# Two layers on one core: both heads' transposed probabilities copied out of PSUM by ScalarE

**Trace summary.** The page is one execution under the profiler, slowest core; times in us unless marked ns, Lnnn a source line. Parts: engine busy times, 40 slices in busy tenths (PEclk is TensorE's granted clock), DMA queues, the critical chain, the costliest instruction groups (busy, mean ns, idle before and its releaser), DMA issues.

```text
span 220.8 us, 3972 instructions
## 1 busy us (share of the span) xinstructions
PE 213.6 (97%) x1596; PEld 202.9 (92%) x1596; DVE 168.2 (76%) x230; ACT 140.0 (63%) x218; POOL 14.3 (6%) x38
## 2 busy tenths in 40 slices
PE   7999999999999999999999999999999999999990
PEld 3899999999999999999999999988999999998880
DVE  2897996989978999899777998869426879548433
ACT  5893997999895985715496907833028570185353
POOL 4587000000000000000000000000000000000000
PEclk9999999999999999999999999999999999999997
DMA  6999877740654299303499366480900640000005
GB/s 172 383 406 422 350 278 284 275 178 3 202 194 177 76 355 355 168 3 83 103 338 377 150 236 238 178 304 0 371 12 0 202 181 0 3 0 0 3 0 190
DMA packets 9505, 40.01 MB, mean 181 GB/s; under 512 B 1296, under 2 KB 2960, under 8 KB 5776
## 3 DMA queue, kind: packets, MB, share of 16 engines
q1 hardware_dynamic: 9200, 39.46, 48.7%
q10 hardware_dynamic: 288, 0.31, 0.4%
HBM read 37.66 MB, written 1.05 MB: 175 GB/s over the span
## 4 chain that ended last, share of the span: by engine, by line
PE 86%; DVE 8%; ACT 2%; issue 2%; POOL 0%; DVEq 0%; ACTq 0%; POOLq 0%
PE work L302 60%; PE acc L302 25%; DVE wlo L811 3%; DVE rot L979 1%; PE work L461 1%; ACT whi L552 1%; ACT xn L733 0%; ACT xn L725 0%; DVE xt L1069 0%; DVE tr L981 0%; DVE ti L981 0%; DVE hh L1005 0%; DVE work L990 0%; DVE ti L983 0%; DVE tr L983 0%
## 5 line engine op out<-in xcount | busy, mean ns | idle before, releaser
L302 PE MATMUL work<-hhi,whi 128*128 128x256 f32 x304 | 87.6, 288 | 0.0
L302 PE MATMUL work<-hlo,whi 128*128 128x256 f32 x304 | 84.9, 279 | 0.0
L302 PE MATMUL work<-hhi,wlo 128*128 128x256 f32 x304 | 84.9, 279 | 0.0
L811 DVE TENSOR_TENSOR wlo<-raw,whi 128x2048 fp32r<-128x2048 f32 (+2 forms) x35 | 70.9, 2043 | 6.5 <-ACT whi L552 5.8
L552 ACT ACTIVATE whi<-raw 128x2048 fp32r<-128x2048 f32 (+2 forms) x35 | 59.2, 1712 | 1.0 <-DMA raw<-w 0.8
L302 PEld LDWEIGHTS work<-hhi,wlo 128*128 128x128 f32 x304 | 57.6, 189 | 0.0
L302 PEld LDWEIGHTS work<-hhi,whi 128*128 128x128 f32 x304 | 57.2, 188 | 0.3
L302 PEld LDWEIGHTS work<-hlo,whi 128*128 128x128 f32 x304 | 57.2, 188 | 0.3
L715 ACT ACTIVATE ix<-work,rtok 128x256 f32<-128x256 f32 x8 | 3.4, 472 | 30.9 <-PE work L302 30.9
L302 PE MATMUL acc<-yhi,whi 128*128 128x256 f32 x64 | 18.0, 281 | 0.0
L302 PE MATMUL acc<-ylo,whi 128*128 128x256 f32 x64 | 18.0, 281 | 0.0
(11 more groups left out here) (116 smaller groups left out, 331.7 us busy)
## 6 DMA issues: line engine op xcount, KB each, us to landing
raw<-w SPq DMA_DIRECT2D x29, 1024.0 KB, 5.4
rr<-w_r SPq DMA_DIRECT2D x4, 512.0 KB, 5.5
raw<-first SPq DMA_DIRECT2D x7, 256.0 KB, 5.1
raw<-w SPq DMA_DIRECT2D x2, 512.0 KB, 6.5
xt<-sq SPq DMA_DIRECT2D x16, 64.0 KB, 2.0
xt<-first SPq DMA_DIRECT2D x3, 256.0 KB, 4.1
out_t<-xt SPq DMA_DIRECT2D x3, 256.0 KB, 2.3
sq<-g_last SPq DMA_DIRECT2D x1, 512.0 KB, 9.2
```

Source lines behind the costliest of these rows:

```text
L302: return pe.matmul(o, w_, x_, start=start, stop=stop, skip_group_check=True)
L811: tt(wlo[s][:, piece(n, c)], raw[n % NRAW][:, piece(n, c)], f(whi[s])[:, piece(n, c)], ALU.subtract)\
```

**Starting point.**

- median of 3 executions: 222.98 us (222.4 to 224.34)
- the profiled execution, its own time: 222.63 us
- its span, first to last instruction: 220.8 us
- outside the span: 1.83 us
- mean granted TensorE clock: 0.993 of full speed
- busy share of the span: PE, PEld, DVE, ACT, POOL: 97%, 92%, 76%, 63%, 6%

**Task.**

```
q, k, v, gate = split(rms_norm(x) @ w_in)          # 1024 -> 4 * 1024
q, k = rotary(q), rotary(k)                        # per head
s = q @ k.T * head_dim ** -0.5, causal             # 256 x 256 per head
p = softmax(s)
o = p @ v
x = x + (o * silu(gate)) @ w_out
```

**Change tried.** VectorE's copy of head 1 is dropped from its order, and ScalarE gets it, behind its copy of head 0 and ahead of the tanh, with a wait for the transposes of head 1. The two semaphores `pT_a` and `pT_v` become one, `pT_rdy`, that each copy raises by one; `pv(r)` waits for 2r + 2, and `value(r)`, which overwrites W[3], for 2r. Nothing that is computed changes.

```
@@ pv
-                pe.wait_ge(pT_a, r + 1)
-                pe.wait_ge(pT_v, r + 1)
+                pe.wait_ge(pT_rdy, 2 * r + 2)
@@ value
-                    pe.wait_ge(pT_v, r)
+                    pe.wait_ge(pT_rdy, 2 * r)
@@ ScalarE, round r
                 act.wait_ge(pT_done, 2 * r + 1)
                 if r:
                     act.wait_ge(o_done, r)
-                nc.scalar.activation(pT[:, 0:3 * P], W[1][:, 0:3 * P], ACT.Copy).then_inc(pT_a, 1)
+                nc.scalar.activation(pT[:, 0:3 * P], W[1][:, 0:3 * P], ACT.Copy).then_inc(pT_rdy, 1)
+                act.wait_ge(pT_done, 2 * r + 2)
+                nc.scalar.activation(pT[:, 3 * P:6 * P], W[3][:, 0:3 * P], ACT.Copy).then_inc(pT_rdy, 1)
                 gate_tanh(NR + r)
@@ VectorE, round r
-                dve.wait_ge(pT_done, 2 * r + 2)
-                nc.vector.tensor_copy(pT[:, 3 * P:6 * P], W[3][:, 0:3 * P]).then_inc(pT_v, 1)
                 silu(NR + r)
```

More of the change, by code:

```diff
@@ L167, in build @@
         s_done, masked, mx_rdy, nb_rdy, exp_rdy, rc_rdy = sems("s_done masked mx_rdy nb_rdy exp_rdy rc_rdy")
-        pr_rdy, pT_done, pT_a, pT_v, o_done = sems("pr_rdy pT_done pT_a pT_v o_done")
+        pr_rdy, pT_done, pT_rdy, o_done = sems("pr_rdy pT_done pT_rdy o_done")
         fin_done, ssq_rdy, bias2_rdy, rms2_rdy, rinv2_rdy = sems("fin_done ssq_rdy bias2_rdy rms2_rdy rinv2_rdy")
```

**Outcome.** Faster: a run takes 0.77% less time than it did.

The changed kernel takes 221.29 us (220.96 to 221.69, 7 runs) against 222.73 us (222.32 to 224.34, 7 runs) before: ratio 0.9923, 95% interval 0.990 to 0.9946. The profiled execution took 220.99 us with a span of 219.0 us, 1.8 us shorter than the span before. The forecast was 221.6 us and a gain of 1.1 to 1.4 us; by the medians it is 1.4 us, by the ratio 1.7 (1.2 to 2.2). The ratios of this document leave out executions more than 1.5% above the fastest of their kernel, three of the twelve of the last experiment.

A forecast was written before the change was run, and what follows sets the result against it. TensorE, 97% busy, was taken to bound the kernel, stalled at `pv` by VectorE's late copy. 222.63 - 1.14 = 221.49 us for the profiled execution, 221.84 from the median; forecast between them 221.6, range 220.3 to 223.2.

The forecast's parts named there:

- What bounds the kernel, and the stall that goes: TensorE, 97% busy, waits at `pv` in rounds 0 to 2 for VectorE's copy queued behind a 2.29 us chunk.
- The size of the stall term: Ahead of `pv`: stalls of 0.27, 0.67 and 0.20 us in rounds 0 to 2, none in round 3; sum 1.14.
- The cover of the new copy: ScalarE's copy of head 1 ends 1.3 us before `pv` is due in round 0, 1.4 in rounds 1 and 2.
- The step of 0.39 on ScalarE: On ScalarE, an instruction behind such a copy starts 0.39 us after it, so the tanh moves 0.39 later.
- the late tanh in round 3: Round 3: tanh ends at 201.58, after VectorE is free at 201.02; `silu` still starts about where it did.
- the 1.04: ScalarE's idle time ahead of rounding y in round 0, 1.70 us before, was to shrink to 1.04.
- What VectorE gives up: VectorE loses four copies of 0.55 us and waits for `pv` that much longer, bringing nothing beyond the stall.
- The joined semaphore at nothing: At `pv`, two semaphore waits become one, an instruction less for TensorE's sequencer; taken as 0.
- The spacing of the matmuls at nothing, with either sign: 256-column matmuls on TensorE, 0.113 or 0.118 apart, might be re-drawn; taken as 0, range -1.3 to +1.6 us.
- The rival with the spacing against the change: Quick matmul stretches behind `pv` turn slow, adding 1.6 us: 223.1 us; chance of ending slower than before 8%.
- one in which something takes the gain back: Something else, the tanh or VectorE's round 1 chain, holds `pv` at the old place: 222.0 to 222.6 us; chance 11%.
- late copies on ScalarE: ScalarE's serial copies make `pv` wait; no gain if the second slips by 1.3 to 1.4 us; chance 4%.

The follow-up runs named there:

- the last experiment: Changed kernel with the first layer's four gate products moved from between projections to inside the next one: 224.0 us, ratio 1.0024 to the kernel before.

**Why the prediction was right, and where it was off.**

**What bounds the kernel, and the stall that goes.** Right, and shown: the stalls go with the copy's place (moved up on VectorE: the same gain), come back in rounds 0 and 2 with an awaited idle instruction, and grow by a copy's step when one is put in front.

**The size of the stall term** was too small: 1.14 predicted. The parts of the table are 0.26, 0.73 to 0.75, and 0.40 for the first three intervals and at least 0.07 for the fourth, 1.47 together. I measured a stall by the start of `pv` alone and wrote that entering it costs nothing. A late `pv` also takes 1.30 from its start to the next projection's matmul, an unstalled one 1.22 or 1.23 (118.70 to 120.00 before, 118.74 to 119.96 after). That is 0.24 in three rounds. The row of the kernel before behind the earlier trace rows:

```profile
120.00 0.37 PE L302 MATMUL work<-hhi,whi 128*128 128x256 f32 x1
```

The last 0.1 is the wider spacing behind the second `pv` in both profiles of before.

**The cover of the new copy**: 1.3 us predicted for round 0 from the copy's end. With the 0.06 that a wait takes, it should be 1.24; found by idle copies, 1.21. The step of 0.39 on ScalarE and the late tanh in round 3 stand in the trace as worked out, and ahead of y 0.98 is left for the 1.04.

**What VectorE gives up**: its longer wait for `pv` was named as a sign, and it didn't come as such. Without the copy of 0.55 it waits 0.12 and 0.19 longer in rounds 0 and 2 and 0.28 less in round 1, 3.4 us in all as before, since `pv` comes earlier too. Nothing of the time hangs on it.

**The joined semaphore at nothing**: right for this change, for a reason that I didn't give. It is worth 0.05 to 0.09 at a `pv` that is late.

**The spacing of the matmuls at nothing, with either sign**: this step was wrong in one respect, and its size was rough. Of the 28 us that I counted as slow, some 23 are 256-column matmuls; the others have 512 columns, whose two distances lie closer together (0.229 and 0.233 us). I treated the kinds as a draw that the change could re-make for better or worse. In the profiles of the changed kernel and of its unstalled variants, 6 in all with the attempt on the gates, everything behind the mark takes 97.31 or 97.32. In the 8 profiles with a late `pv`, the interval behind the third one is 27.26 to 27.28 four times, 27.09 once and 26.64 to 26.70 three times. The unstalled kernels so kept the quick kind there in every profile and gained up to 0.62 more. The single times go with it: 222.09 to 224.34 in all 92 runs of the kernel before that stand beside the others, 220.95 to 221.76 in 13 of the changed one. The rival with the spacing against the change didn't come, nor did one in which something takes the gain back.

That late copies on ScalarE would bite beyond some 1.3 us was right as well. What each further copy costs was not: against three idle copies, four cost 2.36 and five 2.25 us behind the mark, as wide spacing came with the four and hardly with the five.

Open is what picks the kind. That the release comes from VectorE is not needed: four idle copies on ScalarE gave wide spacing in all three rounds and five gave none behind `pv`. That the wide kind behind the third `pv` goes with a late `pv` is seen in 8 profiles against 6, not explained. Lateness can't be all of it: with four idle copies, with the joined semaphore alone and with both copies on VectorE the matmuls between the transposes of round 0 and the first late `pv` were wide already, and the first layer is wide from 28 to 108 us with no wait of TensorE at all.

**What to carry to other kernels.**

In an engine's in-order queue a short copy that TensorE waits for belongs ahead of a long chunk that nobody needs soon; which engine makes it is secondary, and the cover ahead of its consumer can be measured by idle instructions. Read a stall on TensorE from the distances of starts, add what the first late products take longer, and compare intervals between fixed marks of the program in two profiles of each kernel, because an interval that repeats to 0.01 us tells more than single times that spread over two. Where a chain through other engines sets an interval, TensorE's own speed in it is free, and once the stall is gone it isn't.

**What the runs showed of the hardware.**

The same matmuls of 256 columns ran 0.113 or 0.118 us apart at a granted clock of 1.00, in stretches that begin at seams of the program (transposes, scores, `pv`); in the kernel before, with its late `pv`, two profiles differ in them. A wait of TensorE for two semaphores ended 0.14 us after the later event, one for a single semaphore 0.05 to 0.06. A TensorE group that started late took 0.08 us longer by itself, 0.10 with the joined semaphore.
